# The adaLN weights by halves, the rotary angles first, and two attention weights fetched later

### What is the reference?

```python
mod = jnp.einsum('bd,de->be', jax.nn.silu(c), w_ada[l]) + b_ada[l]      # (B, 3*1024)
shift, scale, gate = jnp.split(mod, 3, axis=-1)
h = rms_norm(x, norm_pre[l]) * (1.0 + scale[:, None, :]) + shift[:, None, :]
proj = jnp.einsum('bsd,de->bse', h, w_in[l])                            # (B, 2048, 3072)
xa, ga, q, k, v, gb = jnp.split(proj, SPLIT_IDX, axis=-1)
...
ang = positions.astype(jnp.float32)[..., None] * inv_freq
cos = jnp.cos(ang)[:, :, None, :]
sin = jnp.sin(ang)[:, :, None, :]
```

### What was edited?

w_ada is loaded and added up as 16 pieces of 128 x 1024 (512 KB), the eight of the shift part first, then the eight of the scale part. The columns are made in two sets of eight, the shift's as soon as its sum is there. The angles come at the front of VectorE's and ScalarE's programs. The mask is loaded behind w_ada. The first projection waits for hT by pairs of chunks. GpSimd asks for the first LRU weights once shift piece 5 is in (5 MB of SyncE's loads, before: 7 MB), for q's once scale piece 3 is in, for v's once scale piece 6 is in; before, v's and then q's were asked for when 1 MB of w_ada was outstanding.

```diff
-            def ld_ada(kc):
-                sp.dma_start(out=wada_sl[kc], in_=wada_d[kc * 128:(kc + 1) * 128, 0:2 * D]).then_inc(sem("ld_wada%d" % kc), 16)
+            def ld_ada(h, kc):
+                sp.dma_start(out=wada_sl[kc][:, h * D:(h + 1) * D], in_=wada_d[kc * 128:(kc + 1) * 128, h * D:(h + 1) * D]).then_inc(sem("ld_wada%d" % (8 * h + kc)), 16)
...
-            ld_ada(0)
             sp.dma_start(out=posi, in_=pos_d).then_inc(sem("ld_pos"), 16)
-            ld_x(0)
-            sp.dma_start(out=mask32, in_=mask_d).then_inc(sem("ld_mask"), 16)
-            for t in range(1, 4):
-                ld_ada(t)
+            for t in range(4):
+                ld_ada(0, t)
                 ld_x(t)
             for t in range(4, 8):
-                ld_ada(t)
+                ld_ada(0, t)
+            for t in range(8):
+                ld_ada(1, t)
+            sp.dma_start(out=mask32, in_=mask_d).then_inc(sem("ld_mask"), 16)
             sp.dma_start(out=wbd.rearrange("p g m -> p (g m)"), in_=wbd_d).then_inc(sem("ld_wbd"), 16)
             for t in range(4, NB):
                 ld_x(t)
...
-            pool.wait_ge(sem("ld_wada4"), 16)
+            pool.wait_ge(sem("ld_wada5"), 16)
             load_x(0, 0)
             load_x(1, 0)
-            pool.wait_ge(sem("ld_wada6"), 16)
+            pool.wait_ge(sem("ld_wada11"), 16)
+            load_w("q")
+            pool.wait_ge(sem("ld_wada14"), 16)
             load_w("v")
-            load_w("q")
...
-            def ada_columns():
-                pe.wait_ge(sem("v_acc"), 8)
+            def ada_columns(h):
+                pe.wait_ge(sem("v_acc"), 8 * h + 8)
                 pe.wait_ge(sem("p_const"), 3)
-                for i in range(16):
-                    ins = pe.matmul(bank(5, i, i + 1), lhsT=acc[:, i * 128:(i + 1) * 128], rhs=ones32[:, 0:1], start=True, stop=True)
+                for i in range(8):
+                    ins = pe.matmul(bank(4 + h, i, i + 1), lhsT=acc[:, h * D + i * 128:h * D + (i + 1) * 128], rhs=ones32[:, 0:1], start=True, stop=True)
                 ins.then_inc(sem("t_modc"), 1)
...
-                if cj == 0:
+                if cj == 0 and s > 0:
                     modulated(tc)
                 o = turn(PROJI[s, g])
                 for kc in range(8):
+                    if s == 0 and g == 0 and kc % 2 == 0:
+                        pe.wait_ge(sem("v_hT" if kc % 4 else "a_hT"), 2 * (kc // 4) + 2)
...
             # ScalarE
-            x_square(0, range(4))
-            x_rstd(0)
             act.wait_ge(sem("v_ang"), 9)
             act.activation(out=SN, in_=ANG, func=AF.Sin).then_inc(sem("a_sin"), 1)
-            act.wait_ge(sem("v_g1"), 3)
-            hT_even(0, (0, 2))
             act.wait_ge(sem("v_ang"), 14)
             act.wait_ge(sem("v_trig"), 2)
             act.activation(out=SN, in_=ANG, func=AF.Sin).then_inc(sem("a_sin"), 1)
+            x_square(0, range(4))
+            x_rstd(0)
+            act.wait_ge(sem("v_g1"), 3)
+            hT_even(0, (0, 2))
...
             # VectorE
-            for kc in range(3):
-                ada_sum(kc)
-            ada_sum(3)
-            x_norm(0)
-            for kc in range(4, 8):
-                ada_sum(kc)
...
             wrap(5)
...
+            ada_sum(0, 0)
+            ada_sum(0, 1)
             dve.wait_ge(sem("a_sin"), 1)
...
             wrap(10)
+            for kc in range(2, 6):
+                ada_sum(0, kc)
             dve.wait_ge(sem("a_sin"), 2)
             dve.tensor_copy(out=cosF, in_=SN).then_inc(sem("v_trig"), 1)
+            for kc in range(6, 8):
+                ada_sum(0, kc)
+            x_norm(0)
+            for kc in range(8):
+                ada_sum(1, kc)
+                if kc == 3:
+                    dve.wait_ge(sem("t_modc"), 1)
+                    dve.tensor_tensor(out=smc(SM_SHIFT, 8), in0=bank(4, 0, 8), in1=ppc(PP_BSH, 8), op=ALU.add).then_inc(sem("v_g1"), 1)
+            dve.wait_ge(sem("t_modc"), 2)
+            dve.scalar_tensor_tensor(out=smc(SM_G1, 8), in0=bank(5, 0, 8), scalar=1.0, in1=ppc(PP_BSC, 8), op0=ALU.add, op1=ALU.add).then_inc(sem("v_g1"), 1)
...
+            hT_odd(0, (1, 3))
```

More of the change, by code:

```diff
@@ L400, in _ @@
                 load_x(1, cj)
-            pool.wait_ge(sem("v_acc"), 8)
+            pool.wait_ge(sem("v_acc"), 16)
             for cj in range(4):
@@ L547, in _ @@
                 x_transpose(0, p)
-            ada_columns()
+            ada_columns(0)
+            ada_columns(1)
             pe.wait_ge(sem("ld_wbd"), 16)
@@ L905, in _ @@
             dve.tensor_copy(out=ident, in_=ident32).then_inc(sem("v_const"), 1)
-            dve.wait_ge(sem("ld_mask"), 16)
-            dve.tensor_copy(out=maskT, in_=mask32).then_inc(sem("v_const"), 1)
             dve.wait_ge(sem("a_sp"), 2)
@@ L916, in x_norm, with ada_sum @@
                     dve.tensor_scalar(out=xn[b], in0=xs[b], scalar1=smc(SM_RSTD + 4 * tc + b), scalar2=None, op0=ALU.mult).then_inc(sem("v_xn"), 1)
-            def ada_sum(kc):
-                dve.wait_ge(sem("ld_wada%d" % kc), 16)
+            def ada_sum(h, kc):
+                a = acc[:, h * D:(h + 1) * D]
+                w = wada_sl[kc][:, h * D:(h + 1) * D]
+                dve.wait_ge(sem("ld_wada%d" % (8 * h + kc)), 16)
                 if kc == 0:
                     dve.wait_ge(sem("a_sc"), 1)
-                    dve.tensor_scalar(out=acc, in0=wada_sl[0], scalar1=smc(SM_SC), scalar2=None, op0=ALU.mult).then_inc(sem("v_acc"), 1)
+                    dve.tensor_scalar(out=a, in0=w, scalar1=smc(SM_SC), scalar2=None, op0=ALU.mult).then_inc(sem("v_acc"), 1)
                 else:
-                    dve.wait_ge(sem("v_acc"), kc)
-                    dve.scalar_tensor_tensor(out=acc, in0=wada_sl[kc], scalar=smc(SM_SC + kc), in1=acc, op0=ALU.mult, op1=ALU.add).then_inc(sem("v_acc"), 1)
+                    dve.wait_ge(sem("v_acc"), 8 * h + kc)
+                    dve.scalar_tensor_tensor(out=a, in0=w, scalar=smc(SM_SC + kc), in1=a, op0=ALU.mult, op1=ALU.add).then_inc(sem("v_acc"), 1)
             def hT_odd(tc, ps_):
@@ L982, in _ @@
             wrap(10)
+            for kc in range(2, 6):
+                ada_sum(0, kc)
             dve.wait_ge(sem("a_sin"), 2)
             dve.tensor_copy(out=cosF, in_=SN).then_inc(sem("v_trig"), 1)
+            for kc in range(6, 8):
[8 more added lines that the diff above has]
+            dve.scalar_tensor_tensor(out=smc(SM_G1, 8), in0=bank(5, 0, 8), scalar=1.0, in1=ppc(PP_BSC, 8), op0=ALU.add, op1=ALU.add).then_inc(sem("v_g1"), 1)
+            dve.wait_ge(sem("v_g1"), 2)
+            dve.tensor_tensor(out=smc(SM_G1, 8), in0=smc(SM_G1, 8), in1=ppc(PP_NPRE, 8), op=ALU.mult).then_inc(sem("v_g1"), 1)
+            dve.wait_ge(sem("v_g1"), 3)
+            hT_odd(0, (1, 3))
+            dve.wait_ge(sem("ld_mask"), 16)
+            dve.tensor_copy(out=maskT, in_=mask32).then_inc(sem("v_const"), 1)
             def conv(s):
```

### Where does the old version spend its time?

How to read it: one execution, slowest core, us unless ns; L and a number is a source line. 1 busy time by engine, 2 the same in 40 slices (tenths; PEclk the granted TensorE clock), 3 DMA queues, 4 the chain that set the end, 5 groups by cost and what they waited for, 6 DMA issues and landing times.

```text
span 536.7 us, 11494 instructions; the slowest of 8 cores (527.0 to 536.7 us)
## 1 busy us (share of the span) xinstructions
PE 418.3 (78%) x4180; PEld 229.0 (43%) x4180; DVE 349.8 (65%) x491; ACT 337.1 (63%) x494; POOL 97.8 (18%) x92
## 2 busy tenths in 40 slices
PE   0025999699799859899998753699999999299993
PEld 0025344354344324344443322476777777034441
DVE  0577567576879968969877364577877786224432
ACT  3202389779688638676668867678888887133331
POOL 1030000000000100000000000124543345135675
PEclk9999999989899979899998895589999999689998
DMA  8999960410202482630000072550000001208996
GB/s 213 341 302 208 210 178 12 106 53 1 78 2 79 82 155 78 159 78 2 1 0 1 1 227 86 75 87 4 3 4 2 4 3 33 90 28 277 302 303 228
DMA packets 15640, 54.95 MB, mean 102 GB/s; under 512 B 1632, under 2 KB 3808, under 8 KB 13920
## 3 DMA queue, kind: packets, MB, share of 16 engines
q1 hardware_dynamic: 12816, 45.81, 27.3%
q0 software_dynamic: 2768, 8.39, 9.8%
HBM read 52.10 MB, written 10.49 MB: 117 GB/s over the span
## 4 chain that ended last, share of the span: by engine, by line
PE 45%; DVE 15%; ACT 15%; DMA 12%; issue 8%; POOL 1%; SPq 1%; DVEq 1%; POOLq 0%; ACTq 0%
PE ps L655 10%; DMA big<-x 10%; PE ps L620 10%; PE ps L508 8%; PE ps L590 7%; PE ps L489 4%; DVE big L1020 3%; DMA big<-w_att 2%; ACT L734 2%; PE ps L503 2%; PE ps L530 2%; DVE big L1050 2%; DVE big L916 2%; ACT big L734 2%; DVE big L1052 2%
## 5 line engine op out<-in xcount | busy, mean ns | idle before, releaser
L508 PE MATMUL ps<-big 128*128 128x512 bf16 x384 | 93.0, 393 | 16.6 <-DMA big<-w_att 8.5
L844 ACT ACTIVATE big<-ps 128x1024 bf16<-128x1024 f32 x76 | 75.3, 1018 | 12.3 <-PE ps L590 11.7
L1115 DVE TENSOR_TENSOR big<-big 128x1024 bf16<-128x1024 bf16 x76 | 67.3, 911 | 23.6 <-ACT big L844 22.6
L620 PE MATMUL ps<-big 128*64 128x32 bf16 (+2 forms) x1784 | 72.6, 243 | 2.3 <-ACT big L764 1.8
L489 PE MATMUL ps<-big 128*128 128x512 bf16 x256 | 62.7, 399 | 8.7 <-ACT big L689 4.3
L508 PEld LDWEIGHTS ps<-big 128*128 128x128 bf16 x384 | 37.4, 100 | 63.0 <-issue 25.5
L590 PE MATMUL ps<-big 64*128 64x32 bf16 (+1 forms) x984 | 51.5, 251 | 16.1 <-ACT big L844 8.1
L655 PE MATMUL ps<-big 128*128 128x512 bf16 x256 | 58.8, 392 | 5.8 <-DVE big L1136 4.5
L620 PEld LDWEIGHTS ps<-big 128*64 128x64 bf16 x1784 | 52.6, 124 | 14.1 <-issue 10.5
L590 PEld LDWEIGHTS ps<-big 64*128 64x128 bf16 x984 | 35.2, 136 | 32.9 <-issue 32.2
L410 POOL COPY big<-big 128x3 f32<-128x3 f32 x16 | 4.0, 247 | 247.1 <-DVE big L998 247.1
(11 more groups left out here) (112 smaller groups left out, 618.8 us busy)
## 6 DMA issues: line engine op xcount, KB each, us to landing
big<-x SPq DMA_DIRECT2D x32, 512.0 KB, 6.6
big<-w_ada SPq DMA_DIRECT2D x8, 1024.0 KB, 19.2
out<-big SPq DMA_DIRECT2D x16, 512.0 KB, 4.3
big<-w_att POOLq DMA_DIRECT2D x4, 1024.0 KB, 16.8
big<-w_ada SPq DMA_DIRECT2D x8, 512.0 KB, 5.0
big<-vscr SPq DMA_DIRECT2D x2, 2048.0 KB, 10.5
big<-w_lru POOLq DMA_DIRECT2D x8, 256.0 KB, 27.9
vscr<-big SPq DMA_DIRECT2D x1, 2048.0 KB, 13.3
```

Of the source, the lines that this page charges most:

```text
L508: ins = pe.matmul(o, lhsT=hT[:, kc, i * 128:(i + 1) * 128], rhs=W_[:, kc, :], start=(kc == 0), stop=(kc == 7))
L620: ins = pe.matmul(of, lhsT=lh, rhs=rh, start=fresh[what, a], stop=False, skip_group_check=True)
L844: act.activation(out=Pt[pt], in_=view(ps[:, sb_ * 512:sb_ * 512 + 1], [[512, 2], [1, 512]]), func=AF.Exp, scale=0.125).then_inc(sem("a_e"), 1)
L1115: dve.tensor_tensor(out=pv, in0=pv, in1=mview, op=ALU.mult).then_inc(sem("v_p"), 1)
```

### How long did it take before?

| | before |
|---|---|
| median of 3 runs | 538.28 us (536.48 to 538.51) |
| the profiled execution's own time | 538.2 us |
| its span on the slowest core | 536.7 us (cores 527.0 to 536.7) |
| TensorE busy | 418.3 us, 78% of the span |
| VectorE busy | 349.8 us, 65% |
| ScalarE busy | 337.1 us, 63% |
| GpSimd busy | 97.8 us, 18% |
| HBM read and written | 52.10 MB, 10.49 MB |
| DMA busy, 0 to 20, 20 to 40, 40 to 55, 55 to 70 us | 0.86, 1.01, 1.01, 0.99 |

### What happened to the run time?

New time over old: 1.0053, so slower.

| | before | after |
|---|---|---|
| median | 538.11 us (536.48 to 538.70) | 540.92 us (539.82 to 541.60, and one of 555.15) |
| ratio of after to before | | 1.0053, 95% interval 1.0038 to 1.0069 |
| profiled execution's own time, and span of its slowest core | 538.2, 536.7 us | 540.34, 538.5 us |
| mean span of the 8 cores | 533.6 us | 535.7 us |

The account below looks back on a forecast made before the run. Until about 75 us the loads and the chain hanging on them bound the kernel. At the transposes, 2 us gained at best and 0 to 2 us lost gave about -0.8 us: 537.5 us, range 532.5 to 542.5 us.

Parts of the forecast that it names:

- The chain behind w_ada becomes some 6 us shorter: From w_ada's last piece to the first projection: half the addition, half the columns remain; start some 6 us earlier.
- The last piece of w_ada comes 4 to 6 us later, at 44 to 47 us: At w_ada's loads: q's weights requested with 2 MB outstanding instead of 1 MB; last piece 4 to 6 us later.
- The projection starts when hT, the modulated and transposed input, is there: At the first projection: it may start with two chunks of hT instead of all eight, about 1.5 us.
- x's fourth block lands 0 to 4 us later: Before the next 512 rows' transposes: the last of x's four blocks lands no sooner, probably 0 to 4 us later.
- 2 us gained at best there, 0 to 2 us lost if x lands at 68 to 70 us: about -0.8 us: At the transposes of the next 512 rows: best gain 2 us, loss 0 to 2 us, net about -0.8 us.
- The strongest way to the other side: Earlier load of q delays w_ada and x; transposes 77 to 78 us, 541.5 us; slower by over 0.5%: chance 0.23.

### Why the prediction missed the direction

The forecast was 537.5 us (532.5 to 542.5), 0.8 us below the kernel before; the kernel took 540.92 us, 2.8 us above it.

**Main cause.** The transposes of the next 512 rows need the next four blocks of x, and x's fourth block landed 3.8 us later: at 69.4 us instead of 65.6, in the mean of the cores. With TensorE's wait for wbd moved behind the first projection, these transposes started 6.2 us behind that landing on each of the eight cores. By this, x had 1.9 us to spare in the kernel before (65.6 and 6.2 us make 71.8, and the transposes started at 73.7), and the other 1.9 us of its delay are lost. The start moved from 73.69 to 75.87 us, by 2.2 us; by the same working the remaining 0.3 us are what the late wbd (56.1 us instead of 44.5) adds through TensorE's wait for it. From there to the end both kernels take 459.8 us.

x and wbd are late because SyncE's queue, which brings them behind w_ada, shares the DMA engines packet for packet with GpSimd's queue of the projection weights: from 42 to 48 us the two had 102 and 106 packets on one core before, 132 and 128 after. The change gives SyncE's queue more packets to bring through that stretch, as w_ada's rows are halved to 4 KB, and starts the other queue earlier, as the first LRU weights and q's are asked for sooner; the mask with its 1 KB rows now stands in that stretch as well. Tried alone in the kernel before, rows of 4 KB in sixteen loads cost 1.9 us and brought x 4.1 us later; nearly the same early requests cost 4.9 us, but by w_ada's end (46.4 us on the slowest core instead of 40.7) and the projection behind it, with x 2.2 us later; the late mask alone cost nothing (538.07 us). How the three share the delay in the changed kernel is not shown, for there no single one brought x back: with the requests put back it landed at 69.5 us (541.09 us), with w_ada in eight loads of whole rows at 71.0 us (542.83 us), with the mask in front at 68.7 us (541.41 us).

Step by step:

- *The chain behind w_ada becomes some 6 us shorter.* Right. With TensorE's wait for wbd moved out of the way it took 7.4 us from the last addition to the first projection instead of 13.9.
- *The last piece of w_ada comes 4 to 6 us later, at 44 to 47 us.* The mechanism was right, the size a little large: VectorE's last addition starts at 44.03 us instead of 40.69 on the slowest core, +3.3 us. The forecast saw only the earlier request for q. With the old requests put back, 2.0 of the 3.3 us came back (mean of the cores); how the other 1.3 us divide among the halved rows, their sixteen loads and the new order was not taken apart, and the forecast had not looked at any of them.
- *The projection starts when hT, the modulated and transposed input, is there.* This was missed. TensorE's program waits for wbd ahead of it, and wbd stands behind w_ada and the mask in the same queue. The stop there was 7.37 us on the slowest core, and on six of the eight cores the chain of waits leads through wbd. But it is not what decides: with that wait moved the projection started 5.5 us sooner, at 51.07 us, TensorE then stood still at the transposes, and these started at 75.8 us as in the changed kernel; the kernel was no faster (0.7% above the kernel before, the changed kernel 0.5%).
- *x's fourth block lands 0 to 4 us later.* It was 3.8 us, at the bad end.
- **The step that failed** is the sum: "2 us gained at best there, 0 to 2 us lost if x lands at 68 to 70 us: about -0.8 us". x did land at 69.4 us, and the term for it was right in kind and size: its 0 to 2 us lost were 1.9. But the 2 us to be gained existed only with x as early as before, and they were still counted beside a later x. By the measured slack, -0.8 us would have needed x only 1.1 us later, where the forecast itself had 0 to 4 us and gave no reason for the early end. In place of the gain the runs showed a loss of 1.9 us by x's delay of 3.8 us, and 0.3 us more by the wait for wbd, which the sum did not have.
- *The strongest way to the other side: the earlier load of q delays both w_ada's end and x, the transposes start at 77 to 78 us, 541.5 us.* The time was met within 0.6 us and both loads were late, but part of this is luck. The transposes started at 75.33 us on the core with the longest span and at 75.87 us in the mean (77.07 us on the last core), and the earlier requests were not all of it: with them put back the kernel still took 541.09 us.

What stays open: the old requests and the whole rows together in the changed kernel, with or without the mask in front, were not tried, so it is not shown what would bring x back while the shorter chain is kept. The delay of x by cut rows was 4.1 us with sixteen loads but 2.0 us with eight, so that the number of loads, or the order that came with it, may have a part. And a late mask is harmless alone, but in the changed kernel it held wbd up by 3.9 us and x by 0.7, and more may come of it beside early requests.

### What carries over to other kernels?

Where the loads of the first stage keep all DMA engines busy, a request that is issued earlier is paid for by what stands behind in the other queue; count for each queue the packets still to come when the other one starts, not only the bytes. Before a chain is made shorter, look at every wait ahead of its last consumer, and at the next load that the same engine needs: the gain ends at the first of them. And when two effects meet in a wait, take the later of the two times instead of adding a gain to a loss.

### What did the runs show of the hardware?

- Two queues that both have work got nearly equal counts of packets in the same stretch, whatever the packets' size: 106 and 102 packets with 0.85 and 0.38 MB, 128 and 132 with 0.92 and 0.20 MB, 84 and 86 with 0.21 and 0.62 MB. The time of the engines is not shared equally, and not by the bytes written either: in the first GpSimd's queue had 84% of it and SyncE's 20%, in the third GpSimd's, which reads f32 and stores bf16, had 48.4% for a quarter of the bytes. The equality does not last to the end of a queue's work: from 61 to 65 us in the kernel before, while x's fourth block was still outstanding, the counts on that core were 266 and 106; why is not shown.
- Rows of 4 KB moved as fast as rows of 8 KB from 12 to 22 us, with the queue alone (327 GB/s in both, mean of the cores). From 0 to 30 us, still alone, sixteen loads with 4 KB rows moved 277 GB/s, eight loads with 4 KB rows 284, and eight with 8 KB rows 287. So most of what the smaller rows cost arose beside the other queue.
- Loads of 64 partitions x 8 KB, one half of the partitions after the other, moved 222 GB/s on a core where loads of 128 partitions moved 337, with the DMA share at 1.02 against 1.00: the view says fully busy in both. The kernel took 550.95 us. The Trainium skill, page "DMA: Bandwidth & Descriptors", section "Rules for kernel authors", advises against splitting a transfer into partition halves because both use the same engines; this case agrees with the advice, and the measured loss was a third of the rate. The reason for the loss is not shown.
